# Hybrid decoder trunk: loops written out, a raw ring of 3 and a split ring of 4, modulation sums as columns, bias rows read backwards

### What does this kernel compute?

```python
def swiglu(h, w_gate, w_up, w_down):
    return (jax.nn.silu(h @ w_gate) * (h @ w_up)) @ w_down

def sandwich(x, mod, i, ln_pre, ln_post, fn, res_w):
    shift, scale, gate = mod[:, i, 0][:, None, :], mod[:, i, 1][:, None, :], mod[:, i, 2][:, None, :]
    h = rms_norm(x, ln_pre[i]) * (1 + scale) + shift
    return x + res_w * gate * rms_norm(fn(h), ln_post[i])

def token_mixing(u, ...):
    y_a = swa_sink_attention(...)        # 8 heads, window 128, a sink, bias by distance
    y_b = nsa_attention(...)             # compressed + selected + window, bias by distance
    y_c = stick_breaking_attention(...)  # 8 heads
    gates = jax.nn.sigmoid(proj("merge_gate")).reshape(bsz, s, N_BRANCH, D_MODEL)
    merged = (gates[:, :, 0] * (y_a @ w_branch[0]) + gates[:, :, 1] * (y_b @ w_branch[1])
              + gates[:, :, 2] * (y_c @ w_branch[2]))
    return merged @ w_out

def reference(...):
    c_act = jax.nn.silu(c)
    for l in range(DEPTH):
        mod = (c_act @ ada_w[l] + ada_b[l]).reshape(bsz, N_SUB, 3, D_MODEL)
        x = sandwich(x, mod, 0, ..., lambda h: swiglu(h, ...), FFN_RES)
        x = sandwich(x, mod, 1, ..., lambda h: token_mixing(h, ...), 1.0)
        x = sandwich(x, mod, 2, ..., lambda h: swiglu(h, ...), FFN_RES)
    return x
```

### What was edited?

- All loops are written out. `w_raw` keeps 3 slots, `w_hi` and `w_lo` get 4, and the splits run one unit further ahead; `w2v` moves into the arena.
- `sum_rows` and `turn_rows` become `sum_cols`: products with a block of the partial sums as the stationary operand and a column of ones, which leave the sums as columns.
- In the opening the 16 blocks of `ada_w` are multiplied by c on TensorE, one column per 128x128 block (`first_columns`), instead of on VectorE. The eight blocks of the first gate are summed by VectorE in the first two FFN steps and added up by TensorE in step 3.
- The bias rows are stored in reverse order and read backwards by VectorE; the flip, its matrix and ScalarE's copies are gone. Their gather is issued after the first two weight splits, and the constants come by ScalarE's queue behind it.

```diff
-RING = 3
+RAW = 3
+RING = 4
+AHEAD = 4
...
+            for n in range(4, 8):
                 first_modulation(n)
-
-            def load(l, k, j=None):
-                sp.wait_ge(lo_ready, unit_of(l, k) + 1)
-                for dst, src in unit_parts(k, l, j):
-                    sp.dma_start(dst, src).then_inc(raw_full[k % RING], 16)
+            load(0, 0)
+            for n in range(8, 12):
+                first_modulation(n)
+            load(0, 1)
+            for n in range(12, 16):
+                first_modulation(n)
+            load(0, 2)
+            for k in range(4):
+                first_gate(k)
...
             act.wait_ge(setup_dve, 3)
             act.dma_start(A["scratch"][:, :, :].rearrange("a h n -> h a n"), vec[0:8, :, 0:384]).then_inc(scratch_out, 16)
-            act.dma_start(flip, A["k_flip"]).then_inc(flip_in, 16)
+            act.wait_ge(x_in, 16)
+            sqrt_table()
+            for t in range(TOK):
+                rms_of_x(0, 0, t)
+            for t in range(TOK):
+                scale_x(0, 0, t)
+            hi_parts(0, 0)
+            hi_parts(0, 1)
             act.wait_ge(scratch_out, 16)
             sc = A["scratch"]
             for i in range(2):
                 act.dma_start(bias[:, HEADS * i:HEADS * i + HEADS, :],
                               bass.AP(tensor=sc.tensor, offset=i * 8 * 384, ap=[[1, P], [384, 8], [1, 256]])).then_inc(setup_in[2], 16)
-            act.wait_ge(x_in, 16)
-            sqrt_table()
-            for t in range(TOK):
-                rms_of_x(0, 0, t)
-            for i in range(4):
-                act.wait_ge(setup_pe, 9 + i)
-                act.activation(bias[:, 4 * i:4 * i + 4, :].rearrange("p a b -> p (a b)").rearrange("p (a b) -> p a b", b=512),
-                               ps[:, 4 + 2 * (i % 2):6 + 2 * (i % 2), :], ACT.Copy).then_inc(setup_act, 1)
-            for t in range(TOK):
-                scale_x(0, 0, t)
-            hi_parts(0, 0)
-            hi_parts(0, 1)
+            for dst, src in ((neg_tri, "k_negtri"), (causal01, "k_causal01"), (causal_neg, "k_causalneg")):
+                act.dma_start(dst[:, :], A[src]).then_inc(const_in, 16)
+            act.dma_start(cmp_neg[:, :, :], A["k_cmpneg"]).then_inc(const_in, 16)
+            act.dma_start(cmp_01[:, :, :], A["k_cmp01"]).then_inc(const_in, 16)
+            act.dma_start(sink[:, :, :].rearrange("p l h -> p (l h)"),
+                          A["attn_sinks"].rearrange("l h -> (l h)").unsqueeze(0).to_broadcast([P, DEPTH * HEADS])).then_inc(const_in, 16)
             act.wait_ge(mod_made, mods_before(0, 0))
             split_h(0, 0)
             hi_parts(0, 2)
-            own.end()
-            with act.Fori(0, DEPTH) as l:
-                own.n, own.base = 0, l * OWN + OWN
+            hi_parts(0, 3)
+            for l in range(DEPTH):
...
+                def gate_sum(k):
+
+                    acc = ada_acc[:, 2 * D:3 * D]
+                    dve.wait_ge(ada_gate[k % 4], 16 * (k // 4 + 1))
+                    if k == 0:
+                        ins = dve.tensor_scalar(out=acc, in0=ada_raw[:, 0, :], scalar1=c_act[:, 0:1], scalar2=None, op0=ALU.mult)
+                    else:
+                        dve.wait_ge(gate_sums, k)
+                        ins = dve.scalar_tensor_tensor(out=acc, in0=ada_raw[:, k % 4, :], scalar=c_act[:, k:k + 1],
+                                                       in1=acc, op0=ALU.mult, op1=ALU.add)
+                    ins.then_inc(gate_sums, 1)
+
+                def loop_step(j):
 
                     def sums(pair):
-                        if ada and f == 0:
-                            ada_sum(j, pair)
-                        elif ada:
-                            with dve.If(l < DEPTH - 1):
-                                ada_sum(j, pair)
-                    step(j, units, sums)
+                        if j < ADA_FIRST and l == 0 and f == 0:
+                            gate_sum(4 * j + pair)
+                        if f == 0 and (j, pair) == (3, 0):
+                            dve.wait_ge(cols_ps, l * 4 + 1)
+                            gate(l, 0, 0)
+                        if f == 0 and (j, pair) == (4, 0):
+                            gate_turned(0, l * 3 + 1)
+                        if 0 <= j - ADA_FIRST < ADA_STEPS and (f == 0 or l < DEPTH - 1):
+                            ada_sum(j - ADA_FIRST + 1, pair)
+                    step(j, lambda i: lo_parts(l, k0 + 3 * j + AHEAD + i), sums)
...
-                dve.tensor_tensor(job_s[:, b, 0:P], ps[:, SB + b, 0:P], row[:, P:2 * P], ALU.add)
-                dve.tensor_tensor(job_s[:, b, P:3 * P], ps[:, SB + b, P:3 * P], row, ALU.add).then_inc(s_read, 1)
+                backwards = lambda last, n: bass.AP(tensor=row.tensor, offset=row.offset + last, ap=[list(row.ap[0]), [-1, n]])
+                dve.tensor_tensor(job_s[:, b, 0:P], ps[:, SB + b, 0:P], backwards(P - 1, P), ALU.add)
+                dve.tensor_tensor(job_s[:, b, P:3 * P], ps[:, SB + b, P:3 * P], backwards(2 * P - 1, 2 * P), ALU.add).then_inc(s_read, 1)
...
-            def sum_rows(src, n, halfway=None):
-
+            def sum_cols(src, n, mods_read):
+
+                pe.wait_ge(mod_made, mods_read)
                 for i in range(n):
-                    if halfway and 2 * i == n:
-                        halfway()
-                    ins = pe.matmul(ps[0:n, MODB, 0:P], sel[:, 31 - i:31 - i + n], src[:, i * P:i * P + P],
-                                    start=i == 0, stop=i == n - 1)
-                ins.then_inc(rows_ps, 1)
-
-            def turn_rows(n, r):
-
-                pe.wait_ge(rows_ready, n)
-                pe.matmul(ps[:, MODB, 256:256 + r], rows[0:r, :], ident[0:r, 0:r], start=True, stop=True).then_inc(cols_ps, 1)
+                    ins = pe.matmul(ps[:, MODB, 256 + i:257 + i], src[:, i * P:i * P + P], ones[:, :], start=True, stop=True,
+                                    skip_group_check=True)
+                ins.then_inc(cols_ps, 1)
...
-                h_columns(l, 2 * f)
-                gate_up(k0, 0, 0, 0, first=True)
-                gate_up(k0 + 1, 1, 0, 0, first=True)
-                gate_up(k0 + 2, 0, 1, 0)
-                if f == 0:
-                    pe.wait_ge(ada_done, 24)
-                    sum_rows(ada_acc[:, 2 * D:3 * D], KC)
-                turn(0)
-                if f == 0:
-                    turn_rows(l * 4 + 2, KC)
-                gate_up(k0 + 3, 1, 1, 0)
-                if f == 0:
-                    gate_row(0, l * 3 + 1)
-                down(k0 + 4, 0, 0, True, False)
-                with pe.Fori(2, FSTEPS) as j:
-                    gate_up(k0 - 1, 0, j, j)
+                if l or f:
+                    h_columns(l, 2 * f)
+                gate_up(k0, 0, 0, first=True)
+                gate_up(k0 + 1, 1, 0, first=True)
+                for j in range(1, FSTEPS):
+                    gate_up(k0 + 3 * j - 1, 0, j)
                     turn(j - 1)
-                    gate_up(k0, 1, j, j)
-                    down(k0 + 1, j - 1, j, False, False)
+                    if f == 0 and j == 3:
+                        if l == 0:
+                            pe.wait_ge(gate_sums, KC)
+                        sum_cols(ada_acc[:, 2 * D:3 * D], KC, mods_before(l, 0))
+                    if f == 0 and j == 4:
+                        gate_row(0, l * 3 + 1)
+                    gate_up(k0 + 3 * j, 1, j)
+                    down(k0 + 3 * j + 1, j - 1, j == 1, False)
                 turn(FSTEPS - 1)
 
                 if f == 0:
                     pe.wait_ge(ada_sums, ada_before(l, 1, 1) + SUMS_AHEAD)
-                    sum_rows(ada_acc, 32)
-                else:
-                    with pe.If(l < DEPTH - 1):
-                        pe.wait_ge(ada_sums, ada_before(l + 1, 0, 1) + SUMS_AHEAD)
-                        sum_rows(ada_acc, 16)
+                    sum_cols(ada_acc, 32, mods_before(l, 0) + 1)
+                elif l < DEPTH - 1:
+                    pe.wait_ge(ada_sums, ada_before(l + 1, 0, 1) + SUMS_AHEAD)
+                    sum_cols(ada_acc, 16, mods_before(l, 2))
                 gate_rows_out(l, 2 * f)
-                if f == 0:
-                    turn_rows(l * 4 + 3, 32)
-                else:
-                    with pe.If(l < DEPTH - 1):
-                        turn_rows(l * 4 + 5, 16)
-                down(k0 + FFN_UNITS - 1, FSTEPS - 1, 0, False, True)
+                down(k0 + FFN_UNITS - 1, FSTEPS - 1, False, True)
...
+            def first_columns(n):
+
+                b, k = n // KC, n % KC
+                pe.wait_ge(ada_full[n % 4], 16 * (n // 4 + 1))
+                for c in range(KC):
+                    i = 256 + b * KC + c
+                    ins = pe.matmul(ps[:, MODB, i:i + 1], ada_raw[:, n % 4, c * P:c * P + P], c_act[:, k:k + 1],
+                                    start=n == 0 and c == 0, stop=n == 15 and c == KC - 1, skip_group_check=True)
+                ins.then_inc(ada_done, 1)
+
```

(181 more changed lines are left out.)

180 lines of the change are left out of this document (66 added, 114 removed).

### What does the profiler show before the change?

One profiled execution on the slowest core, in us unless ns is written; L12 is line 12 of the kernel. 1 busy time (PEld: TensorE's weight loads), 2 busy tenths in 40 slices (PEclk: granted clock), 3 DMA queues, 4 the chain that ended last, 5 costly groups with the idle time before them and its releaser, 6 DMA issues.

```text
span 1490.8 us, 21914 instructions
## 1 busy us (share of the span) xinstructions
PE 1381.9 (93%) x7445; PEld 1152.6 (77%) x7445; DVE 1000.2 (67%) x1419; ACT 716.4 (48%) x954; POOL 8.9 (1%) x25
## 2 busy tenths in 40 slices
PE   1899999799998998999989999979999899899998
PEld 0578888798877786888877888879887678778886
DVE  5568784577877855777655878547787776555454
ACT  1634343554686436443454444453567753644433
POOL 0100000000000000000000000000000000000000
PEclk9999999899999999999999999989999999899999
DMA  9689984623536642888736999454343565265551
GB/s 348 218 291 322 319 301 153 164 86 114 167 122 222 229 167 93 307 276 291 243 115 201 317 328 317 161 162 127 114 141 115 207 228 177 96 197 196 193 173 57
DMA packets 207349, 300.23 MB, mean 201 GB/s; under 512 B 11479, under 2 KB 153359, under 8 KB 205216
## 3 DMA queue, kind: packets, MB, share of 16 engines
q1 hardware_dynamic: 203608, 292.29, 58.6%
q0 software_dynamic: 1408, 4.69, 0.9%
q10 hardware_dynamic: 2248, 2.19, 0.4%
HBM read 298.07 MB, written 1.07 MB: 201 GB/s over the span
## 4 chain that ended last, share of the span: by engine, by line
PE 76%; DVE 8%; issue 7%; ACT 7%; DMA 2%; DVEq 0%; ACTq 0%; SPq 0%
PE ps L1279 23%; PE ps L1281 22%; PE ps L1280 22%; PE ps L1293 2%; ACT w_hi L531 2%; DMA bias<-bias_scratch 2%; PE ps L1359 1%; PE ps L1468 1%; PE ps L1325 1%; ACT arena L554 1%; DVE w_lo L795 1%; DVE x L872 1%; PE ps L1489 1%; PE ps L1313 1%; DVE arena L1020 1%
## 5 line engine op out<-in xcount | busy, mean ns | idle before, releaser
L1279 PE MATMUL ps<-w_hi,h_hi 128*128 128x512 f32 (+2 forms) x1056 | 408.4, 387 | 6.4 <-DVE arena L889 4.7
L1281 PE MATMUL ps<-w_hi,h_lo 128*128 128x512 f32 (+2 forms) x1056 | 400.8, 380 | 0.0
L1280 PE MATMUL ps<-w_lo,h_hi 128*128 128x512 f32 (+2 forms) x1056 | 400.6, 379 | 0.0
L922 DVE TENSOR_TENSOR w_lo<-w_raw,w_hi 128x2048 fp32r<-128x2048 f32 x108 | 247.2, 2289 | 77.0 <-ACT w_hi L611 76.5
L795 DVE TENSOR_TENSOR w_lo<-w_raw,w_hi 128x2048 fp32r<-128x2048 f32 x96 | 219.5, 2290 | 114.8 <-ACT w_hi L531 114.8
L611 ACT ACTIVATE w_hi<-w_raw 128x2048 fp32r<-128x2048 f32 x108 | 206.6, 1913 | 117.3 <-PE ps L1281 117.3
L1279 PEld LDWEIGHTS ps<-w_hi,h_hi 128*128 128x128 f32 x1056 | 201.6, 191 | 44.5 <-DVE arena L889 6.4
L1281 PEld LDWEIGHTS ps<-w_hi,h_lo 128*128 128x128 f32 x1056 | 200.6, 190 | 37.9
L1280 PEld LDWEIGHTS ps<-w_lo,h_hi 128*128 128x128 f32 x1056 | 201.4, 191 | 34.9
L531 ACT ACTIVATE w_hi<-w_raw 128x2048 fp32r<-128x2048 f32 x96 | 182.5, 1906 | 79.9 <-PE ps L1281 75.2
L1279 PE MATMUL ps<-w_hi,act_hi 128*128 128x512 f32 x480 | 188.4, 393 | 0.0
(11 more groups left out here) (204 smaller groups left out, 1450.3 us busy)
## 6 DMA issues: line engine op xcount, KB each, us to landing
w_raw<-in_w_in SPq DMA_DIRECT2D x104, 512.0 KB, 4.7
arena<-in_ada_w SPq DMA_DIRECT2D x48, 1024.0 KB, 7.3
w_raw<-in_ffn_w_gate SPq DMA_DIRECT2D x88, 512.0 KB, 4.1
w_raw<-in_ffn_w_up SPq DMA_DIRECT2D x88, 512.0 KB, 5.1
w_raw<-in_ffn_w_down SPq DMA_DIRECT2D x88, 512.0 KB, 4.0
w_raw<-in_w_branch SPq DMA_DIRECT2D x24, 512.0 KB, 5.1
arena<-in_ada_w SPq DMA_DIRECT2D x16, 768.0 KB, 6.3
arena<-in_ada_w SPq DMA_DIRECT2D x16, 512.0 KB, 6.2
```

The lines of the kernel that those rows point to most:

```text
L922: dve.tensor_tensor(w_lo[:, k % RING, :], w_raw[:, k % RING, :], w_hi[:, k % RING, :].bitcast(F32), ALU.subtract).then_inc(lo_ready, 1)
L1279: pe.matmul(out_, lh, rh, start=first, stop=False, skip_group_check=True)
L1280: pe.matmul(out_, lh, rl, start=False, stop=False, skip_group_check=True)
L1281: return pe.matmul(out_, ll, rh, start=False, stop=last, skip_group_check=True)
```

### What were the times without the change?

| | us |
|---|---|
| median of 3 runs (lowest to highest) | 1494.93 (1490.7 to 1499.3) |
| time of the profiled execution | 1492.58 |
| its span | 1490.8 |
| TensorE (PE) busy | 1381.9 (93%) |
| VectorE (DVE) busy | 1000.2 (67%) |
| ScalarE (ACT) busy | 716.4 (48%) |

### Did it help?

The kernel now needs 2.2% more time.

The changed kernel takes 1526.44 us (median of 4 runs, 1525.69 to 1530.92) against 1493.67 us of the kernel before in the same comparison: a ratio of 1.0221, 95% interval 1.0184 to 1.0258. It is slower by some 33 us. The profiled execution took 1526.32 us, its span is 1524.5 us, and the mean granted clock of TensorE went from 0.975 to 0.948.

The account below looks back on a forecast made before the run. The prediction took TensorE to bound the kernel, with gains mainly possible in the opening. Its sum was 1495 - 7 (opening) - 2 (earlier split weights) - 4 (gate sums) - 2 (fewer loop steps) = 1480 us, range 1469 to 1492.

Parts of the forecast that it names:

- a one-column product costs 0.24 us in the opening: Opening: 128 products of a 128x128 float32 block with one column cost 31 us, so the trunk's first product comes near 50.5.
- waits and slow clock: Opening, before the trunk's first product: an allowance of 2 or 3 us on top of the 128 products and transposes.
- strongest other side: Opening: one-column products at 0.44 us each, 56 us in all, first product near 75 us, kernel 1507 us; slower given 0.09.
- the other column sums cost about what the row sums cost: Sums behind the opening: column sums, like the reversed reads, cost about what they cost now; no term in the sum.
- the fourth slot and the splits one unit further ahead can change little: Trunk: TensorE is busy 1381.9 of 1490.8 us, so a fourth split slot can win little there.
- the change wins some 15 us: Whole kernel: from 1495 us, gains of 7, 2, 4 and 2 us give 1480 us; faster by over 0.5% given 0.71.
- 7 in the opening and 8 behind it: Opening: about 7 us from an earlier first product; behind it 2 and 4 us, and 2 for fewer loop and register steps.
- earlier splits and unhindered gate sums: Behind the opening: split weights ready earlier, some 2 us; gate sums no longer holding TensorE or dipping its clock, about 4.

### Why was the prediction wrong?

The forecast was 1480 us, 15 us faster; the kernel took 1526.44 us against 1493.67 us, 33 us slower. The main cause is TensorE's clock: products that stream a single column ran back to back at half clock (0.50) and left the wide products behind them at 0.50 too. With the opening's 128 such products taken back the kernel took 1509.6 us (16.8 us less), with the late sums as rows 1509.0 us (17.5 us less). The third cause is a queue order, 16.4 us. The changed kernel was not run beside these; by the ratios to the kernel before, the three are 15.5, 17.0 and 15.4 us.

- **That a one-column product costs 0.24 us in the opening: this step failed.** It was priced from four records of another product at 351 us, with TensorE at full clock, and 2 to 3 us were allowed for waits and slow clock. In the opening the products took 0.43 us each from 7 us on. The last 64 took 24.2 us: for 3.3 us behind the 16 transposes they came every 0.22 us, then every 0.43 again; in two other profiled executions of the same opening even that stretch was absent. The first product of the trunk came at 66.66 us and not near 50.5. The prediction named this very course as its strongest other side (56 us of products, first product near 75 us, 1507 us in the end), but gave a slower kernel a chance of only 0.09. It took for granted that a busy TensorE gets its full clock. In the stretch from 42.9 to 57.2 us it was busy for 14.30 of 14.30 us at a clock of 0.50. The Trainium skill, "TensorE: Matmul & The Clock Gate", section "What's actually happening", says that the clock is throttled by default and that activity releases it. The opening agrees with the first part, since its first products came at the spacing of half clock. It does not show the second for one-column products: from 7 to 35 us TensorE was busy with them almost without a break, and the spacing stayed; it changed only behind the 16 transposes, which move 128 columns each. The same section of the Trainium skill says that the gate goes by how busy TensorE has been. The late sums differ from that, and the runs decide: a TensorE busy for 13.60 of 13.60 us stood at 0.50 behind one-column products, and with 96 columns instead of one, in the same places, the clock stayed full.
- **That the other column sums cost about what the row sums cost: this step failed.** At full clock it holds (16 records in 1.84 us, and in the mixing 32 in 3.63 instead of 3.67). But 64 records took 10.39 us instead of 7.17, the gate rows behind them 3.77 instead of 2.04, and the products of the last unit started every 0.43 us instead of every 0.23. The three stretches with such sums at the ends of the FFNs are 17.1 us longer together; with the sums as rows 17.5 us came back, with 96 columns of ones 13.9 us, in a run whose first product of the trunk came 3.1 us later.
- **That the fourth slot and the splits one unit further ahead can change little: this step failed by what it left out.** The splits moved one unit ahead, the table of the modulation loads did not. So a modulation block of 1 MB, itself waiting for its turn, stood in the queue before a unit of weights that was now wanted earlier. ScalarE, whose instructions run in order, waited 5.70 us for it in the middle of a job of the stick-breaking attention, with the job's exponentials behind it, and TensorE waited for those: 28.8 us ahead of the first triangular products instead of 17.3. With the table moved by one unit, and nothing else, the kernel took 1510.0 us, 16.4 us less.
- **That the change wins some 15 us: this held for what is left when the three costs are taken back, though with another opening than the forecast priced.** With the three costs taken back, and loops written out, ring of 4, reversed bias rows and the gather behind the opening kept, the kernel took 1472.7 us against 1492.1 us, 19.4 us less; the forecast for the same was 7 in the opening and 8 behind it. In that run the first product comes at 47.77 us instead of 57.16, a gain of 9.4, but there VectorE sums the 16 blocks and 16 column products are left, where the forecast gave 7 to the 128 products on TensorE. The gain behind the opening is there in the changed kernel too: it starts the trunk 9.5 us late and the late sums of the first FFN 3.9 us late, so 5.6 us came back, where 6 were foreseen from earlier splits and unhindered gate sums.

The size of what was missed, 17.5 + 16.4 + 16.8 = 50.7 us, less the 19.4 us won, is 31 us; 33 were measured, and the 2 us between them are not attributed.

### What carries over to other kernels?

Price a product by the clock that it will itself leave behind, not only by its spacing at full clock: look at what the wide products after it take, and look for a stretch with busy TensorE and a granted clock of 0.50. Where a sum over partitions has to be turned into a column, a moving operand of many equal columns cost less than one column, since the next product could overwrite what was too much. And when a pipeline is made to run one unit further ahead, every other transfer in the same queue has to be placed anew against the unit that is now wanted earlier.

### What did the runs show that was not expected?

- TensorE with products back to back, busy for all of 13.60 us, had a granted clock of 0.50; 32 float32 products with a full stationary block took 10.39 us with one moving column and 7.28 us with 96.
- The clock column of the profile can read 1.00 where nothing was recorded yet: up to 39 us of the changed kernel it did, while a record came every 0.21 to 0.22 us, the spacing of 0.50. The spacing of equal products shows the clock there.
- At full clock a record of such a product took the same with one column (16 records in 1.84 us, 0.115 each) as with 96 (64 in 7.28, 0.114 each): up to there the columns were free.
- Moving eight loads of a layer by one place in a queue was worth 16.4 us of 1526, without any engine or queue being busy to its limit: between 440 and 540 us of the changed kernel TensorE is busy for 86.2 of 100 us and the DMA share is 0.53.
